# Experts and combining in one block, results scattered by half rows, blanking in the first projection

## What was changed

The results of an expert leave by an indirect scatter on GpSimd, a half row (512 numbers) per partition, to places that routing works out; the index of an empty place is out of bounds and nothing is written for it. Since whole blocks are no longer written, all of `y_rows` (48 blocks of 64 rows) is zeroed once, by GpSimd, in the block of the first projection; the zeroing of the 16 overflow blocks in the scan goes. The combining stage's programs run in the experts' block, behind each engine's own program, with its tiles over the experts' down weights and with the same PSUM banks; each of its ten gathers has a semaphore of its own, and ScalarE and VectorE wait for the one they read. The first weight split of the short convolution moves from the combining stage to the end of the experts' programs. The overflow loop takes two slots instead of four.

```diff
@@ phase_project
+            if conditioning:
+                @block.gpsimd
+                def _(pool):
+                    nc.gpsimd.memset(k.acc[:, :], 0.0).then_inc(blank, 1)
+                    pool.wait_ge(blank, 1)
+                    for i in range(0, NBLK * CAP, P):
+                        pool.dma_start(k.y_rows[i:i + P, :].rearrange("p (c f) -> p c f", c=2),
+                                       k.acc[:, 0:512].unsqueeze(1).to_broadcast([P, 2, 512])).then_inc(blanked, 16)
+                    pool.wait_ge(blanked, 16 * (NBLK * CAP // P))
@@ phase_ssd
-                for i in range(NE * CAP, NBLK * CAP, P):
-                    sp.dma_start(k.y_rows[i:i + P, :].rearrange("p (c f) -> p c f", c=4),
-                                 zeros[:, :].unsqueeze(1).to_broadcast([P, 4, 256])).then_inc(s["stored"], 16)
@@ phase_route, TensorE
+                pe.wait_ge(s["sums"], 1)
+                for h in range(2):
+                    last = nc.tensor.matmul(sl_bank[h * CAP:(h + 1) * CAP, 2 * CAP:2 * CAP + NE], k.ident[0:CAP, 0:CAP],
+                                            sums[:, :], start=True, stop=True, skip_group_check=True)
@@ phase_route, VectorE
                 V.tensor_scalar(r.tok[:, :], sl_ps[:, :], BIG, None, ALU.add).then_inc(s["tok"], 1)
+                V.tensor_copy(sums[:, :], sl_ps[:, 0:NE]).then_inc(s["sums"], 1)
...
+                dve.wait_ge(s["twice"], 1)
+                empty = x32[:, 0, :]
+                step(V.tensor_scalar(empty, sl_bank[:, 2 * CAP:2 * CAP + NE], -0.5, BIG, ALU.is_gt, ALU.mult))
+                step(V.tensor_tensor(r.half_row[:, :], empty, half_id[:, :], ALU.add))
@@ phase_experts, GpSimd
+            def scatter(n):
+                p = n % 2
+                pool.wait_ge(done["yo"], n + 1)
+                nc.gpsimd.indirect_dma_start(out=halves, out_offset=bass.IndirectOffsetOnAxis(
+                                                 ap=r.half_row[:, n:n + 1], axis=0),
+                                             in_=yo[p][:, :], in_offset=None,
+                                             bounds_check=2 * NBLK * CAP - 1, oob_is_err=False).then_inc(put[p], 16)
+            halves = k.y_rows.rearrange("r (h d) -> (r h) d", h=2)
             for n in range(2, NE):
                 pool.wait_ge(done["tr"], n - 1)
                 ex.gather(r, n)
+                if n >= 4:
+                    scatter(n - 4)
+            for n in range(NE - 4, NE):
+                scatter(n)
+            for p in range(2):
+                pool.wait_ge(put[p], 16 * (NE // 2))
@@ phase_experts, VectorE and ScalarE
+            if slots:
+                dve.wait_ge(k.w_hi[0], k.rounds + 1)
+                nc.vector.tensor_tensor(slots.lo[0][:, :, :], slots.raw[0][:, :, :], slots.hi[0][:, :, :], ALU.subtract)\
+                    .then_inc(k.w_lo[0], 1)
...
                 if n >= 2:
-                    act.wait_ge(put[p], 32 * (n // 2))
+                    act.wait_ge(put[p], 16 * (n // 2))
                 nc.scalar.activation(yo[p][:, :], y_ps[p][:, :], ACT.Copy).then_inc(done["yo"], 1)
-                act.wait_ge(done["yo"], n + 1)
-                for c in range(2):
-                    act.dma_start(k.y_rows[n * CAP:(n + 1) * CAP, c * 512:(c + 1) * 512], yo[p][64 * c:64 * c + 64, :])\
-                       .then_inc(put[p], 16)
...
+            nc.scalar.preload_act_table_set("silu_and_others")
@@ phase_experts, each engine of its block (here GpSimd)
                 pool_main(pool)
                 when_more(pool, more[4])
+                combine["gpsimd"](pool)
@@ combine_programs (before: phase_combine, in a block of its own)
+                                             bounds_check=NBLK * CAP - 1, oob_is_err=False).then_inc(gathered[t][i], 16)
...
+            act.wait_ge(gathered[t][0], 16)
...
+            dve.wait_ge(gathered[t][1], 16)
             dve.wait_ge(s["sc"], t + 1)
```

More of the change, by code:

```diff
@@ L253, with add_upper_at @@
     begin = None
-    def add_upper(self, ctx):
-        self.hi = [self.k.sb(f"{self.name}_hi{b}", [P, self.kt, 256], F32R, ctx=ctx) for b in range(2)]
+    def add_upper_at(self, at):
+        assert at % 32 == 0
+        self.hi = [self.k.nc.alloc_sbuf_tensor_at(f"{self.name}_hi{b}", [P, self.kt, 256], F32R,
+                                                  offset=at + b * self.kt * 1024) for b in range(2)]
     def aim(self, w):
@@ L2656, in __init__ @@
         self.slot = k.sb(f"route{layer}_slot", [P, 2, TT], I32, ctx=ctx)
+        self.half_row = k.sb(f"route{layer}_half_row", [P, NE], I32, ctx=ctx)
         self.weight = k.sb(f"route{layer}_weight", [P, 2, TT], ctx=ctx)
@@ L2800, in _ @@
                 last.then_inc(s["slots"], 1)
+                pe.wait_ge(s["sums"], 1)
+                for h in range(2):
+                    last = nc.tensor.matmul(sl_bank[h * CAP:(h + 1) * CAP, 2 * CAP:2 * CAP + NE], k.ident[0:CAP, 0:CAP],
+                                            sums[:, :], start=True, stop=True, skip_group_check=True)
+                last.then_inc(s["twice"], 1)
             @block.scalar
@@ L3021, in load_ahead, with phase_experts @@
         self.load_gu(sp, last, last, self.gu_ready[last])
-def phase_experts(k, layer, r, ex, slots=None):
+def phase_experts(k, layer, r, ex, begun, slots, combine):
     nc, io = k.nc, k.io
     nm = f"ex{layer}_"
-    S, G, MORE = ex.SLOTS, ex.GU_SLOTS, 4
+    S, G, MORE = ex.SLOTS, ex.GU_SLOTS, len(ex.OVERFLOW_GU)
     with ExitStack() as ctx:
@@ L3041, in phase_experts @@
         assert nc.sbuf_base <= ex.LATE_AT
[L3042 to L3045, removed]
+        assert nc.sbuf_base <= ex.LATE_AT
+        bank = lambda b, t, half: begun.ps[b][t][:, half, :]
+        tr_ps = [bank(0, 0, b).rearrange("p (j c) -> p j c", c=CAP) for b in range(2)]
+        gu_ps = bank(0, 1, 0)[:, 0:2 * P].rearrange("p (a c) -> p a c", c=P)
+        ht_ps = bank(0, 1, 1)[:, 0:P]
+        y_ps = [bank(1, 0, b) for b in range(2)]
         done = {n: k.sem(f"{nm}a{n}") for n in ("tr", "he", "gu", "sg", "hid", "htp", "ht", "y", "yo")}
@@ L3188, in pool_program @@
                                                  bounds_check=T - 1, oob_is_err=False).then_inc(g[n % 2], 16)
+                for b in range(2):
+                    pool.wait_ge(st[b], 16 * MORE * rounds + 32)
             def tensor_program(pe):
@@ L3280, in _ @@
                 when_more(sp, more[0])
+                combine["sync"](sp)
             @block.tensor
@@ L3295, in _, with combine_programs @@
                 when_more(pool, more[4])
-def phase_combine(k, layer, r, h_hi=None, slots=None, buf=None, begun=None):
+                combine["gpsimd"](pool)
+def combine_programs(k, layer, r, ex, begun, h_hi=None, slots=None, buf=None):
     nc = k.nc
@@ L3531, in moe @@
-def moe(k, layer, ctx, following=None):
+    at = ex.at_results
+    y = nc.alloc_sbuf_tensor_at(nm + "y", [P, TT, 2, D], F32, offset=at)
+    sq = nc.alloc_sbuf_tensor_at(nm + "sq", [P, 2, KT, P], F32, offset=at + TT * 2 * D * 4)
+    gated = nc.alloc_sbuf_tensor_at(nm + "gated", [P, KT, NB, NQ], F32, offset=at + TT * 2 * D * 4 + 2 * KT * P * 4)
+    rs = nc.alloc_sbuf_tensor_at(nm + "rs", [P, TT], F32, offset=at + TT * 2 * D * 4 + 2 * KT * P * 4 + KT * TS * 4)
+    tr_ps = [t.rearrange("p a (k c) -> p (a k) c", c=P) for t in begun.ps[0]]
@@ new lines, in combine_programs, with sync_program @@
+    bc2 = begun.ps[1][0]
+    stats = [begun.ps[1][1][:, i, 0:8] for i in range(2)]
+    bc = bc2.rearrange("p a b -> p (a b)")
+    FIRST, LAST = (slice(0, P), slice(0, 4)), (slice(0, TS), slice(4, 5))
+    def sync_program(sp):
+        if slots:
+            sp.wait_ge(gathered[0][0], 16)
+            sp.dma_start(buf[:, :, :, :], k.io["sc_state"]).then_inc(s["stored"], 16)
+            sp.wait_ge(s["stored"], 16)
+        if final:
+            out = k.io["yT"].rearrange("(k p) t -> p k t", p=P)
+            for j in range(KT):
+                sp.wait_ge(s["scaled"], j + 1)
+                sp.dma_start(out[:, j, :], k.hT[:, j, :]).then_inc(s["stored"], 16)
+            sp.wait_ge(s["stored"], 16 * KT)
@@ new lines, in gpsimd_program @@
+    def gpsimd_program(pool):
+        for t, (a, m) in enumerate(TOK):
+            for i in range(2):
+                nc.gpsimd.indirect_dma_start(out=y[0:m, t, i, :], out_offset=None, in_=k.y_rows,
+                                             in_offset=bass.IndirectOffsetOnAxis(ap=r.slot[0:m, i, t:t + 1],
+                                                                                 axis=0),
+                                             bounds_check=NBLK * CAP - 1, oob_is_err=False).then_inc(gathered[t][i], 16)
+        for t, (a, m) in enumerate(TOK):
+            pool.wait_ge(s["squared"], t + 1)
+            nc.gpsimd.tensor_tensor(sq[:, t % 2, 0:4, 0:m], sq[:, t % 2, 0:4, 0:m], sq[:, t % 2, 4:8, 0:m], ALU.add)\
+              .then_inc(s["halved"], 1)
+            pool.wait_ge(s["halved"], t + 1)
```

(173 more changed lines are left out.)

240 lines of the change are left out of this document (28 added, 212 removed).

## The computation

```python
def hier_moe(h, w_group, b_group, w_router, b_router, w_gate, w_up, w_down):
    ...
    gates = jnp.einsum('tk,tke->te', wts, jax.nn.one_hot(expert_id, N_EXPERTS, dtype=f32))
    hg = jnp.einsum('td,edf->tef', t, w_gate)
    hu = jnp.einsum('td,edf->tef', t, w_up)
    hid = jax.nn.silu(hg) * hu * gates[:, :, None].astype(hg.dtype)
    out = jnp.einsum('tef,efd->td', hid, w_down)
# per layer:
#   x = x + m[5] * hier_moe(modulate(rmsnorm(x, ln_ffn_g), m[3], m[4]), ...)
# N_EXPERTS 32, TOP_K 2, D_MODEL 1024, D_EXPERT 256, all float32
```

## Baseline

| | |
|---|---|
| median of 3 runs | 1697.44 us (1691.22 to 1702.63) |
| profiled execution, own time | 1697.64 us |
| its span | 1695.9 us |
| TensorE matmul busy | 1432.3 us (84%) |
| VectorE, ScalarE, GpSimd busy | 38%, 27%, 13% |
| HBM read, written | 368.72 MB, 37.19 MB |

### Profiler output for the unedited kernel

The page is one execution under the profiler, slowest core; times in us unless marked ns, Lnnn a source line. Parts: engine busy times, 40 slices in busy tenths (PEclk is TensorE's granted clock), DMA queues, the critical chain, the costliest instruction groups (busy, mean ns, idle before and its releaser), DMA issues. The chain is left out here.

```text
span 1695.9 us, 24959 instructions
## 1 busy us (share of the span) xinstructions
PE 1432.3 (84%) x10119; PEld 1052.7 (62%) x10119; DVE 638.0 (38%) x1230; ACT 451.1 (27%) x750; POOL 218.7 (13%) x354
## 2 busy tenths in 40 slices
PE   5999889988799878898499988739999849998873
PEld 2999644467498433897355545339999736554433
DVE  4322366642345666733411111153255441111115
ACT  4211355622234523422211110142234221110012
POOL 0000122300013333000111110050000011111004
PEclk8999999998999777898699999959999869999995
DMA  7222596779731503222999999932232399999984
GB/s 306 75 86 97 202 368 249 272 272 360 290 133 49 204 1 143 90 79 102 402 382 388 378 386 395 360 107 68 82 100 79 120 405 384 383 389 395 387 305 158
DMA packets 133591, 399.71 MB, mean 236 GB/s; under 512 B 15842, under 2 KB 67682, under 8 KB 110690
## 3 DMA queue, kind: packets, MB, share of 16 engines
q1 hardware_dynamic: 114370, 359.01, 56.1%
q10 hardware_dynamic: 11488, 21.24, 3.5%
q0 software_dynamic: 7616, 17.84, 3.4%
HBM read 368.72 MB, written 37.19 MB: 239 GB/s over the span
## 5 line engine op out<-in xcount | busy, mean ns | idle before, releaser
L3086 PE MATMUL ex_gups<-ex_gu,ex_he 128*64 128x256 f32 x1536 | 183.5, 393 | 30.6 <-DMA ex_gu<-in_moe_w_up 27.7
L3086 PEld LDWEIGHTS ex_gups<-ex_gu,ex_he 128*64 128x64 f32 x1536 | 110.8, 141 | 88.7 <-DMA ex_gu<-in_moe_w_up 30.8
L3131 DVE TENSOR_TENSOR ex_hid<-ex_sg,ex_gups 128x128 f32<-128x128 f32 x64 | 18.4, 288 | 289.6 <-ACT ex_sg L3155 289.6
L3104 PE MATMUL ex_yps<-ex_dn,ex_hid_t 128*64 128x512 f32 x512 | 123.9, 604 | 0.9 <-DMA ex_dn<-in_moe_w_down 0.4
L2995 POOL DMA_INDIRECT ex_hg<-h_rows,route_tok x64 | 60.8, 949 | 418.6 <-PE ex_trps L3076 409.8
L225 PE MATMUL sc_ps<-h_hi,sc_hi 128*128 128x272 f32 x352 | 101.7, 289 | 0.5 <-PEq L3328 0.5
L225 PE MATMUL sc_ps<-hT_r,sc_hi 128*128 128x272 f32 x352 | 100.9, 287 | 0.0
L225 PE MATMUL sc_ps<-h_hi,sc_w_r 128*128 128x272 f32 x352 | 100.7, 286 | 0.0
L3155 ACT ACTIVATE ex_sg<-ex_gups 128x128 f32<-128x128 f32 x64 | 17.7, 277 | 272.6 <-PE ex_gups L3086 272.6
L3145 ACT ACTIVATE ex_yo<-ex_yps 128x512 f32<-128x512 f32 x64 | 38.2, 597 | 184.8 <-PE ex_yps L3104 184.8
L3124 DVE COPY ex_he<-ex_trps 128x512 f32<-128x512 f32 x64 | 44.3, 692 | 65.8 <-PE ex_trps L3076 65.8
(11 more groups left out here) (540 smaller groups left out, 3366.3 us busy)
## 6 DMA issues: line engine op xcount, KB each, us to landing
ex_dn<-in_moe_w_down SPq DMA_DIRECT2D x64, 1024.0 KB, 26.4
ex_gu<-in_moe_w_gate SPq DMA_DIRECT2D x48, 1024.0 KB, 24.8
ex_gu<-in_moe_w_up SPq DMA_DIRECT2D x48, 1024.0 KB, 26.8
ada_rest_w<-in_ada_w SPq DMA_DIRECT2D x40, 1024.0 KB, 6.5
as_pages<-in_cache_kT SPq DMA_DIRECT2D x32, 512.0 KB, 6.2
as_pages<-in_cache_v SPq DMA_DIRECT2D x32, 512.0 KB, 5.5
y_rows<-ex_yo ACTq DMA_DIRECT2D x128, 128.0 KB, 7.1
qkv_w<-in_mix_w_in SPq DMA_DIRECT2D x12, 1024.0 KB, 5.1
```

Of the source, the lines that this page charges most:

```text
L3086: last = nc.tensor.matmul(gu_ps[64 * q:64 * q + 64, :, :], he[n % 2][:, j, :], ex.gu[n % G][:, :, j, q * P:(q + 1) * P], start=(j == 0), s ...
L3104: last = nc.tensor.matmul(y_ps[n % 2][64 * c:64 * c + 64, :], hid_t[:, m * CAP:(m + 1) * CAP], ex.dn[n % S][:, m, c * 512:(c + 1) * 512], ...
L3131: nc.vector.tensor_tensor(hid[:, :], sg[:, :], gu_ps[:, 1, :], ALU.mult).then_inc(done["hid"], 1)
```

## Forecast, written ahead of the run

DMA engines were taken to set the pace in both expert stages. 1697.4 - 15 (skipped rows) - 4 (seams) + 2 (routing) + 2 (blanking) = 1682 us, range 1665 to 1698.

## Timing with the edit

New time over old: 1.0036, so close to no change.

The changed kernel takes 1701.5 us (median of 20 runs) against 1695.76 us of the kernel before: the ratio is 1.0036, with a 95% interval of 1.0023 to 1.0049. It is slower by a third of a per cent, where 1682 us was forecast, with a range up to 1698.

What follows compares the result with a forecast made beforehand.

Steps and rivals of the forecast that it cites:

- I count 2 us lost: First projection: the blanking, grown from 4.2 to 12.6 MB, fills the DMA engines for 32 us and costs 2 us.
- so I count 15 us: Both expert stages: skipping empty places saves 3.9 MB per layer, 20 us in all, partly hidden, so 15 us gained.
- I count 4 us for both seams: Experts to combining stage: one block, a semaphore per gather and layer 0's earlier weight split gain 4 us.
- The routing's extra steps give back 2 us: Routing: its extra steps cost 2 us, added to the forecast time.
- The strongest way to the other side: Blanking blocks projection weight loads for 32 us, experts give back few us: about 1722 us; slower by over 1% given 0.11.

## Afterwards

### Why the prediction was wrong

The main cause of the outcome, slower instead of faster, is the blanking in the first projection. Put alone into the kernel before, it cost 13.4 us (1710.1 for 1696.7); with each of its transfers waiting for the one ahead, the changed kernel took 1690.8 us instead of 1701.5. All 24 transfers were issued within 17 us, and one weight load that was issued with 9.4 of their 12.6 MB still to move took 18.0 us instead of 5.1. The larger part of the distance to the forecast lies in the expert stages: the forecast change was 15 us down and the measured one 5.7 up, and of these 20.7 us the blanking makes 8.7 and the skipped result rows 11.7. Without the blanking's loss the rest of the change gave 6 us.

Point by point:

- The step that failed first: "I count 2 us lost" for the blanking. It measured 10.7 us by the run with one transfer at a time and 13.4 us alone. The prediction had its parts: 32 us of full DMA engines, and weight loads that would take longer against a slot of about 12 us. The step that was not taken was to ask how much longer. It priced the delay without working it out. The load that was caught moved nothing for 4.2 us and then got a fifth of the bytes: 1.04 MB against 3.86 MB from 70 to 82 us, in packets of 1 KB against 4 KB. The Trainium skill, page "DMA: Bandwidth & Descriptors", section "Queues, rings and completion order", has the engines take turns by the packet; the counts of 1031 and 1062 packets in these 12 us agree with that, by the packets that the profile counts. The kernel with the blanking alone has 1030 and 1062. That it is the packet size which decides is argued from these counts; no kernel with another packet size was tried.
- The step that failed second: "so I count 15 us" for the skipped result rows. The two expert stages together became 3.3 us shorter (249.9 to 248.5 and 250.5 to 248.6 us). What the bytes are worth on average was right: with no result written at all the stages shrink by 14.3 and 16.6 us for 8.4 MB a layer, 1.8 us per MB, and at that price the skipped 3.9 MB are worth 7.2 us a layer, 14 in all, where 15 were counted. What was wrong is the assumption that the remaining bytes keep that price: scattered, they cost 3.1 us per MB instead of 1.8. Part of the missing 5.6 us a layer is found: a load lands when the last of 16 engines has finished, and with the filled places always in the same part of a block the engines finished 16.8 us apart in the 30th load of down weights (10.7 before), the last of them only 1.0 us earlier. With the places rotated from expert to expert they finished 4.7 us apart, and the stages became 2.7 and 3.4 us shorter in the one execution that was profiled; the whole kernel's median fell by 3.3 us, which the noise does not clear. That the same engines were relieved each time is inferred from this; the trace does not name them, and the rotation also moved the rows that the gathers read. The other 2.5 us a layer stay open; it was not tried whether the GpSimd queue, or writing half rows, makes them, or the skipped places, which still leave 944 packets of 8 bytes in the trace of layer 0.
- The Trainium skill, page "DMA: Bandwidth & Descriptors", section "Why a DMA increments its semaphore by 16 and not by 1", says that a transfer's parts run on engines that finish independently. The trace agrees: the 16 completions of one load are spread over 16.8 us.
- "I count 4 us for both seams" held. From the last expert's first product to the first turn of the combining stage it was 25.0 and 22.9 us, and became 22.1 and 21.6, 4.2 us in all. The time from the last result copy to the first gather was to stay about as it was; it did in layer 1 (5.1 and 5.2 us), where the landing of the scatter replaced the barrier, and fell from 7.0 to 5.4 us in layer 0.
- "The routing's extra steps give back 2 us", a loss of 2 us for both layers, can be read for one layer only: from the combining of layer 0 to the experts of layer 1 the traces show 279.8 us before and 281.3 after, 1.5 us more.
- The strongest way to the other side was named: the blanking blocks the projection's loads for its whole 32 us and the experts give back only a few us, for about 1722 us. Its two halves are what happened, but the projection lost 12 us and not 32, as one load and not all of them held TensorE up.

### What to carry to other kernels

A stage whose DMA share is 0.24 is not a free place for a burst: what counts is how late the next transfer that somebody waits for can be, and a wait for the transfer ahead may remove the stall at no cost, as it did here. Look at the largest time to landing, not the median: here 5.5 us in the middle hid an 18.0. Where a transfer is shared by many engines, it lands with the one that finishes last, so ask on which engines saved bytes fall.

### What the runs showed of the hardware that was not expected

- The engines of one queue run far apart under load. With evenly stored blocks the 16 completions of a load of down weights spread from about 2 us early in the expert stage to 10.7 us at the 30th load, in the kernel without any result writes still 11.0 us (216.2 to 227.2), and only with rotated places 4.7. In those two kernels the gathers fill the same places of every block; that this makes the spread was not tried apart.
- The engine that moves a row of an indirect transfer seems to follow from the row's place in the index list: with filled places at about the first two of every four, eight completions of a load came 11 us behind the other eight. The trace does not name the engines, so this is inferred.
- A queue of 1 KB packets beside one of 4 KB packets got 87 GB/s (1.04 MB in 12 us) of the 410 that all queues moved then.
